# The first feed-forward block of a decoder layer started directly behind the last attention block

## The edit

The first block's gate and up products follow the last value product. The last head's transposes come behind pair of products 2 of that block (f = 2), the four tiles of the output projection behind f = 3 to 6, with their evictions and layer norms at the same places on VectorE. The transposes to h2T of block 0, and their evictions (odd halves on ScalarE as shown, even halves on VectorE), become fillers (`ht`) of the last attention; the reload of block 0 moves ahead of it, before the stores of block 6 in SyncE's order. In the last attention, scores are issued two steps ahead where they were one. Five pairs of weight chunks are loaded during it (six before), two behind its last gating product, four behind its last value product. Bank numbers, the order of addresses and the waits follow from this. In all blocks a second half of a projection is now placed ahead of the head's transposes.

```diff
-    NCH, N1A, N1, N2 = 11, 6, 9, 5
+    NCH, NA, NB = 11, 5, 7
...
+            if gb == LAST:
+                out += [(("ht", tt, half), 1.1) for half in range(2)]
...
-        out, spent, passed = [("score", gb, 0, 0)], 0.0, 0.0
+        steps = [(h, kt) for h in range(4) for kt in range(nkt)]
+        ahead = 2 if gb == LAST else 1
+        out, spent, passed = [("score", gb) + st for st in steps[:ahead]], 0.0, 0.0
...
+                    if work and work[0][0][0] in ("q", "k", "v", "wo") and work[0][0][-1] == 1:
+                        out += [work[0][0]]
+                        spent += work.pop(0)[1]
                     out += [("ot", gb, h - 1)]
...
-    plan += [("finA", LAST, 3), ("finB", LAST, 3), ("ot", LAST, 3)]
+    plan += [("finA", LAST, 3)]
...
         for blk in range(NGB):
-            on_ffn(blk)
+            for f in range(NF):
+                on_f(blk, f)
+                if blk == 0:
+                    on_late(f)
...
     for n in range(8):
-        give(("wo", LAST, n // 2, n % 2), n % 4)
+        give(("wo", LAST, n // 2, n % 2), 4 + n % 3)
...
     def tensor_program():
...
+        def ht(tt, half):
+            bank = bank_for(("ht", tt, half))
+            if half == 0:
+                pe.wait_ge(sem("xt%d" % (tt % 2)), at("xt%d" % (tt % 2), (0, tt)))
+            for cc in range(4):
+                kc = half * 4 + cc
+                mm = pe.transpose(bank[:, cc * 128:(cc + 1) * 128], xt2[tt % 2][:, kc * 128:(kc + 1) * 128], ident_f[:])
+            up(mm, "h2tr", tt * 2 + half)
...
-        wo_tile(0)
-        wo_tile(1)
-        b_tr(0, 0)
-        wo_tile(2)
-        b_tr(0, 1)
-        b_tr(0, 2)
-        b_tr(0, 3)
-        wo_tile(3)
+        def late(f):
+            if f == 2:
+                ot(LAST, 3)
+            elif 3 <= f < 7:
+                for half in range(2):
+                    for part in range(2):
+                        wo(LAST, f - 3, half, part)
...
     def scalar_program():
...
+        def ht(tt, half):
+            n = tt * 2 + half
+            if n % 2 == 0:
+                return
+            act.wait_ge(sem("h2tr"), at("h2tr", n))
+            for cc in range(4):
+                kc = half * 4 + cc
+                a = act.activation(out=h2T[:, kc, tt * 128:(tt + 1) * 128], in_=banks[bank_no[("ht", tt, half)]][:, cc * 128:(cc + 1) * 128],
+                                   func=AF.Identity, scale=modT[:, 3, kc, 0:1], bias=modT[:, 2, kc, 0:1])
+            up(a, "h2T0", n)
...
     def vector_program():
...
+        def late(f):
+            if f == 0:
+                finB(LAST, 3)
+            elif f == 2:
+                ot(LAST, 3)
+            elif 3 <= f < 7:
+                gated(LAST, f - 3, 0)
+                gated(LAST, f - 3, 1)
+                lnA(LAST, f - 3)
+        def b_ffn(blk, f):
...
+            if blk == 0 and 4 <= f < 8:
+                lnB(LAST, f - 4)
...
     def gpsimd_program():
...
-        pool.wait_ge(sem("catatt"), at("catatt", ("ot", LAST, 3)))
-        for k in range(N1, NCH):
+        for k in range(NB, NCH):
             load_gu(k)
-        lnA(LAST, 0)
-        lnA(LAST, 1)
-        for k in range(N2):
+        for tt in range(4):
+            lnA(LAST, tt)
+        pool.wait_ge(sem("wo_mm"), at("wo_mm", ("wo", LAST, 3, 1)))
+        for k in range(NB):
             load_d(k)
-        lnA(LAST, 2)
-        lnA(LAST, 3)
-        pool.wait_ge(sem("wo_mm"), at("wo_mm", ("wo", LAST, 3, 1)))
-        load_d(N2)
         for tt in range(4):
             pool.wait_ge(sem("yout%d" % tt), at("yout%d" % tt, LAST))
-        for k in range(N2 + 1, NCH):
+        for k in range(NB, NCH):
             load_d(k)
...
     def sync_program():
...
+            if gb == LAST:
+                load_t(0, 0)
+                load_t(0, 1)
             for tt in range(4):
                 store(gb - 1, tt)
+                if gb == LAST and tt < 2:
+                    load_t(0, tt + 2)
...
```

More of the change, by code:

```diff
@@ L152, in build, with gate_up @@
     sB = lambda n, shp, d: sb(n, shp, d, esB)
-    NCH, N1A, N1, N2 = 11, 6, 9, 5
+    NCH, NA, NB = 11, 5, 7
     wg, wu, wd = [], [], []
-    for k in range(N1):
+    def gate_up(k):
         wg.append(sB("wg%d_sb" % k, [128, 8, 256], BF16))
         wu.append(sB("wu%d_sb" % k, [128, 8, 256], BF16))
-    pad1 = sB("pad1", [128, 512], F32)
-    sg = [sB("sg%d" % i, [128, 512], F32) for i in range(2)]
+    for k in range(NA):
+        gate_up(k)
     h2T = sB("h2T", [128, 8, 512], BF16)
     xt2 = [sB("xt%d" % i, [128, D], F32) for i in range(2)]
-    for k in range(N1, NCH):
[L164 to L167, removed]
+    for k in range(NA, NB):
+        gate_up(k)
+    sg = [sB("sg%d" % i, [128, 512], F32) for i in range(2)]
     gT = sB("gT", [128, NF, 512], BF16)
-    for k in range(N2 + 1, NCH):
+    for k in range(NB, NCH):
+        gate_up(k)
+    for k in range(NCH):
         wd.append(sB("wd%d_sb" % k, [128, 2, D], BF16))
@@ L252, in attention @@
             for kt in range(nkt):
[L253 to L256, removed]
+                n = h * nkt + kt + ahead
+                out += [("score", gb) + st for st in steps[n:n + 1]]
                 out += [("value", gb, h, kt)]
@@ L309, in build, with order_b @@
     act_plan = scalar_order()
-    def order_b(on_tr, on_ffn, on_y, on_ln):
+    def order_b(on_f, on_late, on_tr, on_y, on_ln):
         for blk in range(NGB):
-            on_ffn(blk)
+            for f in range(NF):
+                on_f(blk, f)
+                if blk == 0:
+                    on_late(f)
             if blk + 1 < NGB:
@@ L339, in build @@
             inside_last = True
-        if kind in ("x", "sv", "ot", "qkT"):
+        if kind in ("x", "sv", "ot", "qkT", "ht"):
             gs_ = [it]
@@ L353, in build @@
     pair1_users = [last_on.get(2), last_on.get(3)]
+    give(("ot", LAST, 3), 7)
+    for b in range(3):
+        last_on[4 + b] = ("oev", b)
     for n in range(8):
-        give(("wo", LAST, n // 2, n % 2), n % 4)
+        give(("wo", LAST, n // 2, n % 2), 4 + n % 3)
     def free(g):
+        if g[0] == "oev":
+            return "oev", (LAST, 3, g[1])
+        if g[0] == "ht":
+            n = g[1] * 2 + g[2]
+            return ("h2T0" if n % 2 else "h2T1"), n
         return {"x": "hT", "u": "uT", "s": "gsv", "q": "ropeq", "k": "ropek", "v": "V", "qkT": "qkTev",
@@ L551, in tensor_program @@
                 mod(*args)
+            elif kind == "ht":
+                ht(*args)
             elif kind == "x":
@@ L574, in b_tr @@
                 bk = 6 + (n + 1) % 2
-                if n == 0:
-                    pe.wait_ge(sem("oev"), at("oev", (LAST, 3, 2)))
+                if n == 8:
+                    pe.wait_ge(sem("ywo"), at("ywo", ("wo", LAST, 3, 1)))
                     pe.wait_ge(sem("catatt"), at("catatt", ("ot", LAST, 3)))
@@ new lines, in late @@
+        def late(f):
[6 more added lines that the diff above has]
+        def b_ffn(blk, f):
+            pr = f % 2
+            bg, bu = 2 * pr, 2 * pr + 1
+            fn = blk * NF + f
+            if f == 0:
+                last = (blk * 4 + 3) * 2
+                pe.wait_ge(sem("h2T1"), at("h2T1", last))
+                pe.wait_ge(sem("h2T0"), at("h2T0", last + 1))
+                if blk == 0:
+                    pe.wait_ge(sem("Pt"), at("Pt", (LAST, 3, nkt_of(LAST) - 1)))
+            if fn >= 2:
+                pe.wait_ge(sem("sg"), at("sg", fn - 2))
+            if blk == 0 and f % 2 == 0:
+                pe.wait_ge(sem("wg%d" % (f // 2)), 16)
+                pe.wait_ge(sem("wu%d" % (f // 2)), 16)
+            for kc in range(8):
+                mm = pe.matmul(banks[bg][:, :], wg[f // 2][:, kc, (f % 2) * 128:(f % 2 + 1) * 128], h2T[:, kc, :], start=(kc == 0), stop=(kc == 7))
+            up(mm, "gate", fn)
+            if fn >= 2:
+                pe.wait_ge(sem("gT"), at("gT", fn - 2))
+            for kc in range(8):
+                mm = pe.matmul(banks[bu][:, :], wu[f // 2][:, kc, (f % 2) * 128:(f % 2 + 1) * 128], h2T[:, kc, :], start=(kc == 0), stop=(kc == 7))
+            up(mm, "up", fn)
@@ L631, in b_down @@
                 n = (blk * 4 + tt) * 2 + half
+                if n == 0:
+                    pe.wait_ge(sem("ywo"), at("ywo", ("wo", LAST, 3, 1)))
                 if n >= 2:
@@ L641, in b_down @@
                 up(mm, "down", n)
-        order_b(b_tr, b_ffn, b_down, lambda blk, tt: None)
+        order_b(b_ffn, late, b_tr, b_down, lambda blk, tt: None)
     def scalar_program():
@@ L766, in finA @@
                 o_out(gb, 3, 2)
+        def ht(tt, half):
[8 more added lines that the diff above has]
+            up(a, "h2T0", n)
         for it in act_plan:
             kind, args = it[0], it[1:]
-            if kind == "x":
+            if kind == "ht":
+                ht(*args)
+            elif kind == "x":
                 x(*args)
@@ L801, in b_tr, with b_ffn @@
                 up(a, "h2T0", n)
[L803 to L815, removed]
```

(71 more changed lines are left out.)

## The computation

```python
def reference(x, c, ...):                      # x: 16 x 2048 x 1024, float32
    shift1, scale1, gate1, shift2, scale2, gate2 = split(silu(c) @ ada_w + ada_b, 6)
    h = x * (1.0 + scale1) + shift1
    proj = h @ w_in                            # 1024 x 2560: q, k, v, u, s
    attn_out = diff_attention(q, k, v)         # 4 heads, two causal softmaxes each, RMS norm
    sgu_out = spatial_gating(gelu(u), gelu(s)) # chunks of 128 tokens
    mix = concat([attn_out, sgu_out]) @ w_o    # 1024 x 1024
    x = layernorm(ALPHA * x + gate1 * mix, ln1_g, ln1_b)
    h2 = x * (1.0 + scale2) + shift2
    ffn = (silu(h2 @ w_gate) * (h2 @ w_up)) @ w_down   # 1024 x 2816, 2816 x 1024
    return layernorm(ALPHA * x + gate2 * ffn, ln2_g, ln2_b)
```

## Where the time went without the edit

| | before |
|---|---|
| time, median of 3 (lowest to highest) | 1964.99 us (1963.39 to 1965.95) |
| time of the profiled execution, and its span | 1968.21 us, 1967.2 us |
| TensorE busy (PE) | 1747.8 us, 89% of the span |
| VectorE busy (DVE) | 924.7 us, 47% |
| ScalarE busy (ACT) | 654.8 us, 33% |
| chain of waits that ended last, largest shares | PE 70%, DVE 10%, DMA 7%, issue 6%, ACT 4% |
| mean granted TensorE clock of the eight cores | 0.968 to 0.972 |

### One profiled run, no edit

How to read it: one execution, slowest core, us unless ns; L and a number is a source line. 1 busy time by engine, 2 the same in 40 slices (tenths; PEclk the granted TensorE clock), 3 DMA queues, 4 the chain that set the end, 5 groups by cost and what they waited for, 6 DMA issues and landing times.

```text
span 1967.2 us, 28612 instructions; the slowest of 8 cores (1956.7 to 1967.2 us)
## 1 busy us (share of the span) xinstructions
PE 1747.8 (89%) x10464; PEld 867.1 (44%) x10464; DVE 924.7 (47%) x1878; ACT 654.8 (33%) x1029; POOL 222.1 (11%) x208
## 2 busy tenths in 40 slices
PE   0888788987887898988669999999999999999998
PEld 0445344444443444444334444444444444444443
DVE  1146375654547675655561432516234262533515
ACT  0445246666643556656411111111111111111110
POOL 2123011111011111122220000100000010000001
PEclk9989889999999999999879999999999999999999
DMA  9997411101111211039298110302112030110201
GB/s 164 195 161 80 92 43 65 65 22 65 65 44 65 75 55 65 33 79 127 74 200 165 58 71 12 118 0 85 44 44 86 11 111 8 65 65 11 97 1 64
DMA packets 89052, 145.21 MB, mean 74 GB/s; under 512 B 22099, under 2 KB 59219, under 8 KB 88918
## 3 DMA queue, kind: packets, MB, share of 16 engines
q1 hardware_dynamic: 31670, 106.16, 15.8%
q0 software_dynamic: 57248, 37.23, 15.1%
HBM read 147.04 MB, written 33.55 MB: 92 GB/s over the span
## 4 chain that ended last, share of the span: by engine, by line
PE 70%; DVE 10%; DMA 7%; issue 6%; ACT 4%; POOL 2%; SPq 1%; DVEq 0%; ACTq 0%; POOLq 0%
PE pair L620 16%; PE pair L625 15%; PE bank L637 15%; PE bank L544 4%; PE pair L447 4%; ACT P L754 3%; PE pair L522 3%; DMA kT<-ada_w 3%; PE pair L490 3%; PE bank L447 2%; DMA w_in_sb<-w_in 2%; PE bank L490 2%; DMA xbuf<-x 1%; PE bank L585 1%; DVE small L901 1%
## 5 line engine op out<-in xcount | busy, mean ns | idle before, releaser
L754 ACT ACTIVATE P<-pair 128x1024 bf16<-128x1024 f32 (+1 forms) x320 | 285.4, 897 | 233.4 <-PE pair L527 142.6
L620 PE MATMUL pair<-h2T,wg_sb 128*128 128x512 bf16 x1408 | 334.3, 380 | 5.8 <-DVE ytmp L888 5.8
L625 PE MATMUL pair<-h2T,wu_sb 128*128 128x512 bf16 x1408 | 333.3, 380 | 0.0
L1082 DVE TENSOR_TENSOR gT<-pair,sg 128x512 bf16<-128x512 f32 x176 | 121.0, 691 | 441.3 <-PE pair L625 441.3
L637 PE MATMUL bank<-wd_sb,gT 128*128 128x512 bf16 x1408 | 308.6, 379 | 0.0
L811 ACT ACTIVATE sg<-pair 128x512 f32<-128x512 f32 x176 | 105.1, 597 | 558.6 <-PE pair L620 558.6
L620 PEld LDWEIGHTS pair<-h2T,wg_sb 128*128 128x128 bf16 x1408 | 138.0, 98 | 173.1 <-issue 7.9
L625 PEld LDWEIGHTS pair<-h2T,wu_sb 128*128 128x128 bf16 x1408 | 138.0, 98 | 167.0 <-issue 1.6
L637 PEld LDWEIGHTS bank<-wd_sb,gT 128*128 128x128 bf16 x1408 | 137.8, 98 | 159.8
L544 PE MATMUL bank<-V,P 128*128 128x129 bf16 x2176 | 184.4, 226 | 10.0 <-ACT P L754 9.2
L447 PE MATMUL pair<-w_in_sb,hT 128*128 128x512 bf16 x672 | 166.2, 384 | 23.4 <-DVE rtmp L938 16.5
(11 more groups left out here) (156 smaller groups left out, 1766.4 us busy)
## 6 DMA issues: line engine op xcount, KB each, us to landing
xbuf<-x SPq DMA_DIRECT2D x64, 512.0 KB, 6.6
y<-xbuf SPq DMA_DIRECT2D x32, 512.0 KB, 2.7
xt<-y SPq DMA_DIRECT2D x32, 512.0 KB, 4.6
xr<-y SPq DMA_DIRECT2D x32, 512.0 KB, 3.6
y<-xr SPq DMA_DIRECT2D x32, 512.0 KB, 2.6
wg_sb<-w_gate POOLq DMA_DIRECT2D x11, 512.0 KB, 17.4
wu_sb<-w_up POOLq DMA_DIRECT2D x11, 512.0 KB, 20.3
wd_sb<-w_down POOLq DMA_DIRECT2D x11, 512.0 KB, 38.4
```

The source lines that it names most:

```text
L620: mm = pe.matmul(banks[bg][:, :], wg[f // 2][:, kc, (f % 2) * 128:(f % 2 + 1) * 128], h2T[:, kc, :], start=(kc == 0), stop=(kc == 7))
L625: mm = pe.matmul(banks[bu][:, :], wu[f // 2][:, kc, (f % 2) * 128:(f % 2 + 1) * 128], h2T[:, kc, :], start=(kc == 0), stop=(kc == 7))
L754: a = act.activation(out=Pt[n % 3][:, :, q0:512], in_=pairs[pair_of(gb, kt)][:, :, q0:512], func=AF.Exp, scale=0.125)
L1082: i = v.tensor_tensor(out=gT[:, f, :], in0=banks[2 * (f % 2) + 1][:, :], in1=sg[f % 2][:], op=ALU.mult)
```

## Expected

TensorE was taken to bound everything behind the hand-over, so what leaves that stretch leaves the time. Terms -53.0 + 13.8 + 0.6 + 2.5 + 3.0 + 1.0 - 2.3 + 2.0 gave -32.4 us: 1932.6 us, range 1922 to 1945.

## Measured

Faster: a run takes 1.2% less time than it did.

| | before | after |
|---|---|---|
| time, median (lowest to highest) | 1964.30 us (1963.39 to 1965.95, 4 executions) | 1941.69 us (1939.87 to 1961.94, 4 executions) |
| time of the profiled execution, and its span | 1968.21, 1967.2 us | 1942.39, 1941.3 us |
| TensorE busy | 1747.8 us | 1731.1 us |

The ratio of after to before is 0.9878, 95% interval 0.9861 to 0.9894; 22.6 us less by the medians. Executions in which one die shows a lower clock than the other, as the highest of these four does, are left out of every ratio and comparison in this document.

A forecast was written before the change was run, and what follows sets the result against it.

The forecast's parts named there:

- The hand-over of 53 us would go: Between the last attention's last value product and the first gate product: the change removes this 53 us stretch, which nothing overlaps.
- The output projection and the head's transposes come back as 14.4 us: Between the first block's products on TensorE: 13.8 us of output projection and 0.6 us of head's transposes are put back.
- 2.3 us return because the first products keep their clock: First block's first products: they ran at a clock of 0.79 for 11 us before; keeping their clock gives 2.3 us back.
- Two waits at the start, 2.5 us for the head finish and 3.0 us for the last eviction of h2T: Behind the last attention: two pairs of products only partly cover the finish, 2.5 us; the last eviction delays gates 3 us.
- The fillers add 1 us to the last attention: Last attention: four tiles of transposes on TensorE and four ScalarE evictions fit largely into idle time, adding 1 us.
- The strongest way to a slower kernel: Last attention's one filler bank costs 28 us, first block's clock of 0.8 costs 20 us more: 1981 us; slower 0.03.
- Scoring two steps ahead keeps ScalarE fed: Last attention: issuing scores two steps ahead keeps ScalarE supplied, part of the reason its added cost was put at 1 us.
- Weights are tight, 2 us: First down products: 23 loads and other traffic need about 106 us, products come at about 97; 2 us added.

## Review

### Why the prediction was right, and where its terms were off

The kernel went from 1964.3 to 1941.7 us, 0.9878 times as long (0.9861 to 0.9894). The prediction was 1933 us with a range of 1922 to 1945: the direction and the main mechanism were right, and the gain was 32 us on paper and 23 us on the chip. One term was badly short, the cost in the last attention, and a gain that no term held made up for part of it.

**The main cause.** The first block's products now cover the head finish, the output projection and the layer norms of the last block. In the kernel before, this work stood between the last value product and the first gate product, and TensorE was idle for 30 of those 53 us: 12.4 us for the head finish, 10.0 us for the reload of the next stage's input, 5.8 us for a bank behind the last layer norms. With only this work put back ahead of the first gate product the kernel took 1968.1 us, 1.0005 times the time before (0.9992 to 1.0019): by the two ratios that interleaving is worth some 25 us, the whole net gain. It took the stretch from the last value product to the first gate product from 31.7 to 0.5 us, and lengthened the gate and up products from 84.0 to 90.9 us and the stretch behind the first down product from 819.4 to 823.2 us, which is 20.5 us less for the three together; what is left of the 25 us is within the spread of when the last attention begins. The rest of the change gained nothing without the interleaving: what the transposes to h2T and the reload freed in the hand-over, 21 us, was lost in the attention and the gate and up products.

**The hand-over of 53 us would go.** Right: the stretch from the last value product to the first gate product took 52.9 us and now takes 0.5 us.

**The output projection and the head's transposes come back as 14.4 us, and 2.3 us return because the first products keep their clock.** Right: 12.1 us forecast, and the stretch from the first gate to the first down product grew from 78.7 to 90.9 us, by 12.2. TensorE spent 34.1 us at 1.2 GHz between the last exponential and the first down product before, and none after. The Trainium skill ("TensorE: Matmul & The Clock Gate", Part 1: The HAM clock gate) says that the array runs at half clock when it has been idle and at the full 2.4 GHz when it is kept busy. The trace agrees, with a granted clock of 0.72 where TensorE was busy for 22.9 of 53 us and 1.00 where it was busy for 90.3 of 91 us.

**Two waits at the start, 2.5 us for the head finish and 3.0 us for the last eviction of h2T.** Too careful. The head finish was done 8 us behind the last value product, not 12.5, as VectorE began it 1 us behind that product and not some 4 us, no layer norm being in front of it; and three pairs of products stand ahead of the transposes, not two. The last eviction got in front of the last exponential, so it was paid in the attention. Together 0.5 us.

**The fillers add 1 us to the last attention.** This is the step that failed. The attention grew from 94.0 to 111.0 us. The forecast compared busy times with the length of the attention and took idle time for free time, but this attention is a chain of scores, exponentials and value products in which an engine's idle time is largely the wait for another. With the transposes to h2T and their evictions moved behind it, the attention took 90.2 us, so they cost 20.8 us in it. Of that, 9.6 us are the evictions on ScalarE: with these four given to VectorE the attention took 101.4 us, and TensorE's waits for exponentials fell from 12.4 to 4.8 us on the slowest cores. An eviction of 1.5 us between two exponentials holds back the next scores and values. The remaining 11.2 us are mostly some 6 to 7 us of the transposes' own time on TensorE (forecast 4.2, but part of it runs at 1.2 GHz) and some 4 us more of waits for the one bank that all fillers share (13.9 us with the transposes in the attention, 9.8 us without). TensorE's time at 1.2 GHz in the attention rose from 10.2 to 29.0 us and fell to 17.1 us in both of these runs; these sums hold the slower clock, and its share was not isolated. The strongest way to a slower kernel, as told, was eight halves of h2T holding TensorE for 28 us on one bank, and a first block at a clock of 0.8. The cost of 20.8 us came near its first half in size, but by another path for the most part, as the waits for the bank are some 4 us of it; the second half did not come.

**Scoring two steps ahead keeps ScalarE fed.** Right in kind: with scores issued one step ahead, as before, the whole change took 1948.3 us (0.9919, 0.9901 to 0.9936), and the attention 114.6 us where it took 111.0.

**Weights are tight, 2 us.** Right in kind, short in size: 23 loads were forecast at 106 us, and on the slowest core the first of them was issued at 966.5 us and the last packet of the queue ended at 1074.4 us, 108 us later. The split was another than forecast: the weight queue's own packets took 90.9 us of that stretch (76.4% of 119 us), 4.0 us a load and not 4.3, and the other transfers 26 us (21.9%) and not 6, so the sum is met in part by luck. Waits of 4.8 us and the clock that fell behind them made the stretch 7.2 us longer on that core, 3.8 us by the median. With four of the chunks not loaded, the stretch was 819.4 us again on all cores.

**Not forecast: the last attention began 7 us earlier.** The edit that puts a second projection half ahead of the head's transposes acts in every block. Alone, in the kernel before, it let the last attention begin at 857.3 us, where it was 866.1 us before and 858.9 us with the change. The description of the change names this edit, and the prediction put it at nothing without a reason. Over seven traces with the edit the median start is 857.3 to 862.7 us, so with a single trace of the kernel before the gain is known only as 3 to 9 us. Which wait it shortens was not isolated.

On the slowest cores of the two profiles the terms are -9.5 us before the attention, +17.7 in it, -52.5 at the hand-over, +11.5 in the gate and up products and +7.2 behind them, -25.6 us in all, and the spans differ by 25.9 us. The two largest misses have opposite signs, some 7 us won before the attention and 16 us lost in it, and partly cancel. Without the unforeseen 7 us the kernel would have taken some 1949 us, above the range of the forecast: that the time fell inside it is in part luck.

**What stays open.** Moving ScalarE's evictions to VectorE shortened the attention by 9.6 us and left the kernel at 1944.4 us (0.9882, 0.9855 to 0.9910), with waits for weights of up to 11.2 us in the first down products. The loads began as far ahead of these products as with the change (some 98 us) and took longer, 102 to 114 us against 104 to 108; whether that comes of the shorter attention or only of this execution is open. That fewer loads would turn it into a gain was not tried in one kernel.

### What to carry to other kernels

When serial work at the end of a stage leaves the matrix engine idle, put it between the products of the next stage, and count the gain by the gap in the trace plus the clock it costs; here the gap and what came back on the matrix engine were each within 1 us of their forecast. Do not price work that goes into a loop of dependent engines by their idle shares: ask for each added instruction whether it stands between two links of the chain, and which single buffer it must wait for. And when a gap is closed, count the loads that used to run under it: here 23 loads of some 106 us now had 98.5 us until the first down product, and the last two chunks were waited for.

### What the runs showed of the hardware

The clock of TensorE fell inside a loop that keeps it busy for most of the time: in the last attention TensorE was busy for 78.0 of 96 us at a clock of 0.95 before, and for 87.6 of 113 us at 0.86 after. On the slowest cores the clock fell there twice before, behind waits of 2.0 and 1.7 us, and eight times after, once behind a wait of 4.4 us and seven times behind waits of 1.4 to 2.0 us. The time at 1.2 GHz went from 10.2 to 29.0 us by the medians, while TensorE's waits in the attention went from 17.9 to 26.0 us. The sum of the waits does not set it alone: with the transposes to h2T behind the attention the waits were 13.5 us and the time at 1.2 GHz 17.1 us.

The weight queue moved its 23 loads, each 0.5 MB at the destination, in 104 to 108 us with the change (4.5 to 4.7 us each), over the eight cores of one execution, and in 102 to 114 us with all evictions of h2T on VectorE. The stretch behind the first down product followed the last landing: 819.4 us where it came 4.1 us behind that product, 826.6 us at 9.7 us, 835.4 us at 17.5 us.
